# A two-block network on one core: ScalarE makes the rounded high part of the weighed activations

## The chip, the cores and the metric

The kernel runs on one core of a Trainium2 chip. The metric is the device time of one execution in microseconds; three executions were timed and one more was profiled.

## The reference

Two blocks follow each other on 256 tokens of 1024 features in float32. The first has two layers with gated feed-forward networks, a short convolution and attention. The second has two layers of a mixer, a cross attention and a retrieval layer of 16384 single-neuron experts. The change lies in the last of these:

```python
def retrieve(args):
    hc, ic, gc = args
    u = jnp.take(expert_u, ic, axis=0)
    a = jnp.einsum('cd,chkd->chk', hc, u)
    w = gc * jax.nn.gelu(a, approximate=False)
    return jnp.einsum('chk,chkd->cd', w, jnp.take(expert_v, ic, axis=0))
```

Here `ic` are the experts that a token chose and `gc` their gates.

## The kernel before

**Streamed units.** All weights come from HBM in units of 128 rows x 1024 columns. SyncE loads a unit into one of four `raw` slots (`issue`, L385 to L391). ScalarE copies it to `high`, rounded to the f32r type (`refill`, L954 to L963), VectorE makes `low` = raw - high (`low_parts`, L1336 to L1342; in the first part of a layer of block two GpSimd does, L492 to L501), and TensorE forms each product in three matmuls (`product3`, L526 to L530): low x high, high x high and high x low. SyncE issues the next load into a slot when `low_ready` says that its low part is made. ScalarE refills `high` of a slot when `unit_used` says that TensorE has used the unit.

**The retrieval layer.** The kernel does not gather experts. It goes over all 16384, as 128 groups of 128. For each group j a unit of `expert_u` gives the products of all tokens with 128 experts, ScalarE applies Gelu, and the result (128 experts x 256 tokens) is stored to memory in pairs of groups (`acts_spill`). Meanwhile the gates are spread to a dense table `weight_of` with one 128 x 256 tile for each group. Then comes the **output stage**, 128 units of `expert_v`, one for each group, twice in the program (once in each of two layers). For each:

- SyncE loads the activations of two groups back into `acts_in`, two slots of two groups (`acts_load`, L457 to L461, and the loop L470 to L476).
- VectorE multiplies them by `weight_of` (`weigh`, L1826 to L1833): once into `weighed_hi` (f32r), once into `weighed` (f32), and then subtracts for `weighed_lo`. There are two buffers of each, so unit m+2 is weighed when TensorE has used unit m.
- VectorE makes `low` of the streamed unit that ScalarE just refilled, four units ahead.
- TensorE runs 12 matmuls of 512 columns (`output`, L917 to L926), adding into four banks.

The order on each engine is written out by hand. In VectorE's loop (L1841 to L1846) a step is

```python
wait("unit_used")
weigh(m + 2, i * 4 + (m + 2))
low_parts(1)
```

and in SyncE's loop, four weights and two loads of activations a trip,

```python
for n in range(4):
    issue(io["experts"][i * 4 + (layer * 256 + (NK + 8 + n))])
    if n % 2:
        acts_load(i * 2 + (3 + n // 2), 1 - n // 2)
```

Each `issue` here waits for the `low_ready` of the unit four ahead of it in the stream, and the `acts_load` behind it is held back by that. ScalarE does nothing in this stage but refills (L1282, L1283).

Of the kernel before, what the change touches and what calls it, by code (L numbers as in the profile page):

```python
# [22 lines left out]
KD = D // P  # L23
# [18 lines left out]
UNITS_2 = UNITS_ROUTED + 2 * 128  # L42
# [8 lines left out]
PH, PK, NK = 8, 16, 128  # L51
# [35 lines left out]
    "best_ready": 1, "gate_exp": 1, "choice_ready": 1, "choice_flipped": 3, "picked_ready": 3,  # L87
    "hot_ready": GROUPS, "spread": GROUPS, "spread_copied": GROUPS,
    "spilled0": 8 * PAIRS, "spilled1": 8 * PAIRS, "acts_back0": 8 * PAIRS, "acts_back1": 8 * PAIRS,
    "gelu_done": NK, "weighted": NK,  # L90
    "rows_copied": 4, "rows_flipped": KD, "act_step": 6, "dve_step": 633, "high_ready": UNITS_2, "low_ready": UNITS_2,
    "split": 4 * KD + 2 * XH + 16, "scaled": 4 * KD,
}

# [21 lines left out]
@contextmanager  # L116
def repeat(eng, trips, tallies, per):

    start = {t.name: t.n for t in tallies}
    with eng.Fori(0, trips) as i:  # L120
        for t in tallies:
            if per.get(t.name):
                t.loops.append((i, per[t.name]))
        yield i
        went = {t.name: t.n - start[t.name] for t in tallies if t.n != start[t.name]}
        wanted = {name: per.get(name) for name in went}
        assert went == wanted, (went, wanted)
    for t in tallies:
        if per.get(t.name):
            t.loops.pop()  # L130
            t.n = start[t.name] + trips * per[t.name]


def two_blocks(nc, io):
# [4 lines left out]
    ALU, ACT, AX = mybir.AluOpType, mybir.ActivationFunctionType, mybir.AxisListType  # L139
    ctx = ExitStack()  # L140
    with ctx:
# [5 lines left out]
        def sem(name):  # L147
            sems[name] = ctx.enter_context(nc.semaphore(name))
            return sems[name]
# [39 lines left out]
        def arena(first=0):  # L189
            return Area(arena_at + first, arena_cols - first)  # L190
# [3 lines left out]
        acts_in = acts_area.take("acts_in", 4 * TOK, b=4)  # L194
# [83 lines left out]
        weight_of = arena().take("weight_of", NK * TOK, j=NK)  # L278
# [10 lines left out]
        weighed = hot_area.take("weighed", 2 * TOK, b=2)  # L289
        weighed_hi = hot_area.take("weighed_hi", 2 * TOK, f32r, b=2)  # L290
# [39 lines left out]
        unit_used = sem("unit_used")  # L330
        for name in [
            "mod_used_pe",
            "mod_used_dve",
            "late_full0", "late_full1",
            "late_used",
            "high_ready",
            "low_ready",
            "split",
            "mem_loaded", "mix_loaded",
            "x2_stored", "x2_back",  # L340
            "cond_ready",
            "mod_added",
            "vectors_ready",
            "squared", "summed", "rooted", "scaled", "normed",
            "activated",
            "product_ready",
            "residual_added",
            "conv_done",
            "evacuated",

            "head_summed", "head_rooted", "head_normed", "head_turned", "head_ready",


            "score_ready", "max_ready", "exp_ready", "prob_ready", "flipped", "flip_copied", "pv_ready", "o_copied",


            "z_ready", "z_copied", "soft_ready", "stick_in", "stick_summed", "stick_arg", "stick_exp", "broken", "broken_o",

            "ret_scored", "ret_decayed", "ret_o",
            "mixed_ready", "mean_ready", "centred",  # L360

            "best_ready", "gate_exp", "choice_ready", "choice_flipped", "picked_ready",


            "hot_ready", "spread", "spread_copied",
            "spilled0", "spilled1", "acts_back0", "acts_back1",

            "gelu_done", "weighted", "rows_copied", "rows_flipped",
            "act_step", "dve_step",
            "out_ready", "out_stored",  # L370
        ]:
            sem(name)
        S = sems
# [573 lines left out]
        def _(act):  # L947
            T = tallies()
            all_t = list(T.values())

            def wait(name, k=1):
                act.wait_ge(S[name], T[name].next(k))

            def refill():  # L954

                n = T["unit_used"].n - 1
                slot, value = n % SLOTS, 16 * (n // SLOTS + 2)
                for reg, per in T["unit_used"].loops:
                    assert per % SLOTS == 0
                    value = reg * (per // SLOTS * 16) + value  # L960
                act.wait_ge(raw_full[slot], value)
                act.activation(high[:, slot * UNIT:(slot + 1) * UNIT], raw[:, slot * UNIT:(slot + 1) * UNIT], ACT.Copy)\  # L962
                    .then_inc(S["high_ready"], 1)  # L963

            def used(k=1):
                for n in range(k):
                    wait("unit_used")
                    refill()
# [154 lines left out]
            with repeat(act, 2, all_t, PER_LAYER) as layer:  # L1123
# [155 lines left out]
                for n in range(2):  # L1279
                    T[f"spilled{n}"].next(16)  # L1280

                with repeat(act, NK // 4, all_t, {"unit_used": 4}):  # L1282
                    used(4)  # L1283
                act.dma_start(x2, x2_dram).then_inc(S["x2_back"], 16)
                for s in range(2):
                    for half in range(2):
# [7 lines left out]
        def _(dve):  # L1294
            T = tallies()
            all_t = list(T.values())

            def wait(name, k=1):
                dve.wait_ge(S[name], T[name].next(k))

            def mark(ins):

                ins.then_inc(S["dve_step"], 1)
                T["dve_step"].next()

            def settle():
                dve.wait_ge(S["dve_step"], T["dve_step"].value())

            def hold():

                dve.memset(idle[:, 13:14], 0.0)
# [20 lines left out]
            def lower(lo, whole, hi):  # L1332

                return dve.tensor_tensor(lo, whole, hi.bitcast(f32), ALU.subtract)  # L1334

            def low_parts(units):  # L1336

                for _ in range(units):
                    slot = T["high_ready"].n % SLOTS
                    col = slice(slot * UNIT, (slot + 1) * UNIT)  # L1340
                    wait("high_ready")
                    lower(low[:, col], raw[:, col], high[:, col]).then_inc(S["low_ready"], 1)  # L1342
# [274 lines left out]
            with repeat(dve, 2, all_t, PER_LAYER) as layer:  # L1617
# [208 lines left out]
                def weigh(m, j):  # L1826
                    if m % 2 == 0:
                        wait(f"acts_back{m // 2 % 2}", 16)
                    b = m % 2
                    for out in (weighed_hi[:, b, :], weighed[:, b, :]):  # L1830
                        mark(dve.tensor_tensor(out, acts_in[:, m % 4, :], weight_of[:, j, :], ALU.mult))
                    settle()
                    lower(weighed_lo[:, b, :], weighed[:, b, :], weighed_hi[:, b, :]).then_inc(S["weighted"], 1)  # L1833

                T["spread_copied"].next(GROUPS)
                dve.wait_ge(S["spread_copied"], T["spread_copied"].value(2))
                T["unit_used"].next(NK)
                weigh(0, 0)
                weigh(1, 1)
                hold()  # L1840
                with repeat(dve, NK // 4 - 1, all_t, {"unit_used": 4, "dve_step": 8, "high_ready": 4,  # L1841
                                                      "acts_back0": 16, "acts_back1": 16}) as i:
                    for m in range(4):
                        wait("unit_used")
                        weigh(m + 2, i * 4 + (m + 2))
                        low_parts(1)  # L1846
                for m in range(4):
                    wait("unit_used")
                    if m < 2:
                        weigh(m + 2, NK - 2 + m)  # L1850
                wait("x2_back", 16)
                for k in range(KD):
                    wait("rows_flipped")
# [144 lines left out]
```

## Time and profile before

| what | value |
|---|---|
| median of 3 runs | 4208.53 us (4201.95 to 4208.83) |
| the profiled execution, its own time | 4202.58 us |
| its span, first to last instruction | 4200.8 us |
| TensorE matmuls busy | 3903.5 us (93%) |
| TensorE weight loads busy | 3434.5 us (82%) |
| VectorE busy | 2788.6 us (66%) |
| ScalarE busy | 1610.0 us (38%) |
| GpSimd busy | 639.1 us (15%) |
| mean granted clock of TensorE | 0.969 |

Busy time is the union of an engine's instructions; matmuls are pipelined, so a busy TensorE need not be at its peak. The span is what the engines' instructions cover, and the execution's time lies 1.8 us above it.

### The profile page before, as it was taken

To read this page: it belongs to the slowest core of one execution; us is meant where nothing else is said; L and a number is where in the kernel's file an instruction comes from. 1 tells how busy PE (TensorE), PEld (TensorE's weight loads), DVE (VectorE), ACT (ScalarE), POOL (GpSimd) and SP (SyncE) were. 2 spreads that over 40 slices of the span, in tenths; PEclk is the share of its full clock that TensorE was granted. 3 is DMA by queue.
4 is the path that set the end of the run, shared out by engine and by line. 5 is a ranking of instruction groups with operands and counts; after the bars stand their busy time and mean duration, and the time that the engine had idled before them with its cause. 6 is when DMAs were issued, how large, how long until landed. Compare 5 with 4: busy or idle time off the path is not lost.

```text
span 4200.8 us, 67215 instructions
## 1 busy us (share of the span) xinstructions
PE 3903.5 (93%) x22908; PEld 3434.5 (82%) x22908; DVE 2788.6 (66%) x4610; ACT 1610.0 (38%) x2223; POOL 639.1 (15%) x252
## 2 busy tenths in 40 slices
PE   7999999999999859988899999999888899999998
PEld 5888777886888639977789999888677799998886
DVE  6766767685844456626258777888434397778886
ACT  3222322223222424445344444333354444444333
POOL 0000000000000000055468000000255482000000
PEclk9999999999999989999999999999899999999999
DMA  6554434453532304543246556677533355556775
GB/s 230 167 167 146 150 100 150 136 184 111 178 108 85 100 5 148 183 165 112 95 151 199 188 189 195 229 242 239 171 121 128 106 195 189 188 187 214 243 241 188
DMA packets 203566, 685.34 MB, mean 163 GB/s; under 512 B 22528, under 2 KB 24704, under 8 KB 193920
## 3 DMA queue, kind: packets, MB, share of 16 engines
q1 hardware_dynamic: 174592, 573.45, 42.1%
q10 hardware_dynamic: 28800, 109.59, 7.2%
q8 instruction: 106, 1.74, 0.2%
q14 instruction: 68, 0.56, 0.0%
HBM read 646.25 MB, written 36.70 MB: 163 GB/s over the span
## 4 chain that ended last, share of the span: by engine, by line
PE 70%; issue 13%; POOL 10%; DVE 5%; ACT 0%; POOLq 0%; DMA 0%; SPq 0%; DVEq 0%; ACTq 0%
PE bank L528 22%; PE bank L530 22%; PE bank L529 21%; POOL low L495 10%; PE bank L895 1%; PE bank L894 1%; PE bank L567 1%; DVE h L1324 1%; DVE h_lo L1508 1%; DVE bank L1318 0%; DVE qk_squares L1568 0%; PE bank L640 0%; PE bank L682 0%; PE bank L656 0%; DVE low L1334 0%
## 5 line engine op out<-in xcount | busy, mean ns | idle before, releaser
L962 ACT ACTIVATE high<-raw 128x1024 fp32r<-128x1024 f32 x1044 | 1099.7, 1057 | 1277.8 <-PE bank L530 1055.8
L528 PE MATMUL bank<-h_lo,high 128*128 128x256 f32 (+1 forms) x4432 | 1425.8, 322 | 103.5 <-DVE h_lo L1508 52.0
L529 PE MATMUL bank<-h_hi,high 128*128 128x256 f32 (+1 forms) x4432 | 1404.6, 317 | 0.0
L530 PE MATMUL bank<-h_hi,low 128*128 128x256 f32 (+1 forms) x4432 | 1403.7, 317 | 0.0
L495 POOL TENSOR_TENSOR low<-raw,high 128x1024 fp32r<-128x1024 f32 x248 | 638.9, 2586 | 2852.6 <-ACT high L962 2851.9
L1334 DVE TENSOR_TENSOR low<-raw,high 128x1024 fp32r<-128x1024 f32 x796 | 957.7, 1220 | 158.8 <-ACT high L962 156.7
L528 PEld LDWEIGHTS bank<-h_lo,high 128*128 128x128 f32 x4432 | 859.4, 194 | 180.3 <-issue 59.6
L530 PEld LDWEIGHTS bank<-h_hi,low 128*128 128x128 f32 x4432 | 860.3, 194 | 50.3
L529 PEld LDWEIGHTS bank<-h_hi,high 128*128 128x128 f32 x4432 | 862.0, 194 | 48.2
L528 PE MATMUL bank<-low,weighed_hi 128*128 128x512 f32 x1024 | 399.7, 390 | 4.1 <-DVE weighed_lo L1334 4.1
L530 PE MATMUL bank<-high,weighed_lo 128*128 128x512 f32 x1024 | 399.2, 390 | 0.0
L529 PE MATMUL bank<-high,weighed_hi 128*128 128x512 f32 x1024 | 399.0, 390 | 0.0
L1411 DVE CUSTOM_DVE_ANT_0 late_junk<-late_raw,cond_rows 128x1024 f32<-128x1024 f32 x256 | 313.4, 1224 | 6.7
L528 PE MATMUL bank<-up_lo,high 128*128 128x512 f32 (+1 forms) x768 | 280.4, 365 | 4.8 <-DVE low L1334 2.7
L529 PE MATMUL bank<-up_hi,high 128*128 128x512 f32 (+1 forms) x768 | 280.2, 365 | 0.0
L530 PE MATMUL bank<-up_hi,low 128*128 128x512 f32 (+1 forms) x768 | 280.2, 365 | 0.0
L1234 ACT ACTIVATE acts_out<-bank 128x256 f32<-128x256 f32 x256 | 98.2, 384 | 456.7 <-PE bank L530 456.6
L528 PEld LDWEIGHTS bank<-low,weighed_hi 128*128 128x128 f32 x1024 | 192.7, 188 | 45.1 <-POOL low L495 4.5
L529 PEld LDWEIGHTS bank<-high,weighed_hi 128*128 128x128 f32 x1024 | 192.7, 188 | 40.4
L530 PEld LDWEIGHTS bank<-high,weighed_lo 128*128 128x128 f32 x1024 | 192.5, 188 | 39.9
L1377 DVE SCALAR_TENSOR_TENSOR x<-bank,mod,x 128x256 f32 (+1 forms) x136 | 60.7, 480 | 227.8 <-PE bank L530 225.5
L1360 DVE TENSOR_TENSOR up_hi<-act_out,bank 128x512 f32 (+3 forms) x88 | 54.7, 621 | 221.3 <-PE bank L530 221.3
(260 smaller groups left out, 4417.9 us busy)
## 6 DMA issues: line engine op xcount, KB each, us to landing
raw<-in_experts SPq DMA_DIRECT2D x516, 512.0 KB, 3.3
raw<-in_w SPq DMA_DIRECT2D x176, 512.0 KB, 3.8
late_raw<-in_mod_late ACTq DMA_DIRECT2D x64, 1024.0 KB, 4.8
acts_spill<-acts_out ACTq DMA_DIRECT2D x128, 256.0 KB, 3.6
acts_in<-acts_spill SPq DMA_DIRECT2D x128, 256.0 KB, 3.5
raw<-in_w_in SPq DMA_DIRECT2D x56, 512.0 KB, 3.2
raw<-in_w SPq DMA_DIRECT2D x64, 384.0 KB, 3.2
raw<-in_w SPq DMA_DIRECT2D x64, 320.0 KB, 3.6
```

What stands on the lines that cost most here:

```text
L495: pool.tensor_tensor(low[:, col], raw[:, col], high[:, col].bitcast(f32), ALU.subtract)\
L528: pe.matmul(out, a[0], b[1], start=start, stop=False, **more)
L529: pe.matmul(out, a[0], b[0], start=False, stop=False, **more)
L530: return pe.matmul(out, a[1], b[0], start=False, stop=stop, **more)
L567: mm = pe.matmul(ps[6][:, 0:cols.stop - cols.start], ones, sq[:, k, cols], start=(k == 0), stop=(k == KD - 1))
L894: pe.matmul(out, hot_gated[:, g % 2, 0, q, :], second, start=True, stop=False)
L962: act.activation(high[:, slot * UNIT:(slot + 1) * UNIT], raw[:, slot * UNIT:(slot + 1) * UNIT], ACT.Copy)\
L1234: act.activation(acts_out[:, j % 4, :], ps[j % 2][:, 0:TOK], ACT.Gelu).then_inc(S["gelu_done"], 1)
L1334: return dve.tensor_tensor(lo, whole, hi.bitcast(f32), ALU.subtract)
L1360: mark(dve.tensor_tensor(up_hi[:, j, cols], a, b, ALU.mult))
L1377: ins = dve.scalar_tensor_tensor(out=x1[:, j, c], in0=ps[4 + o][:, n0:n0 + TOK], scalar=mod[:, bass.ds(j * 2 + col, 1)], in1=x1[:, j, c], ...
L1411: dve.tensor_tensor_reduce(out=late_junk, in0=late_raw[:, (2 * slot + u) * UNIT:(2 * slot + u + 1) * UNIT], in1=cond_rows[:, stream, :], s ...
```

## The change

ScalarE makes `weighed_hi` by copying `weighed` to f32r; VectorE forms the product once. `weigh` is split in two: `weigh` makes the product and signals `product_weighed`, and `weigh_rest` waits for ScalarE's `weighed_high` and subtracts. In VectorE's loop `low_parts(1)` stands between the two, and the third weighing stands ahead of the loop, where it has no `low_parts`.

```diff
     "gelu_done": NK, "product_weighed": NK, "weighed_high": NK, "weighted": NK,
-                with repeat(act, NK // 4, all_t, {"unit_used": 4}):
-                    used(4)
+                def weighed_high(b):
+
+                    wait("product_weighed")
+                    act.activation(weighed_hi[:, b, :], weighed[:, b, :], ACT.Copy).then_inc(S["weighed_high"], 1)
+
+                weighed_high(0)
+                weighed_high(1)
+                with repeat(act, NK // 4 - 1, all_t, {"unit_used": 4, "product_weighed": 4}):
+                    for m in range(4):
+                        weighed_high(m % 2)
+                        used()
+                for m in range(4):
+                    if m < 2:
+                        weighed_high(m % 2)
+                    used()
...
                 def weigh(m, j):
                     if m % 2 == 0:
                         wait(f"acts_back{m // 2 % 2}", 16)
+                    dve.tensor_tensor(weighed[:, m % 2, :], acts_in[:, m % 4, :], weight_of[:, j, :], ALU.mult)\
+                        .then_inc(S["product_weighed"], 1)
+
+                def weigh_rest(m):
                     b = m % 2
-                    for out in (weighed_hi[:, b, :], weighed[:, b, :]):
-                        mark(dve.tensor_tensor(out, acts_in[:, m % 4, :], weight_of[:, j, :], ALU.mult))
-                    settle()
+                    wait("weighed_high")
                     lower(weighed_lo[:, b, :], weighed[:, b, :], weighed_hi[:, b, :]).then_inc(S["weighted"], 1)
...
-                weigh(0, 0)
-                weigh(1, 1)
+                for m in range(2):
+                    weigh(m, m)
+                for m in range(2):
+                    weigh_rest(m)
+                wait("unit_used")
+                weigh(2, 2)
+                weigh_rest(2)
                 hold()
...
-                    for m in range(4):
+                    for m in range(3, 7):
                         wait("unit_used")
-                        weigh(m + 2, i * 4 + (m + 2))
+                        weigh(m, i * 4 + m)
                         low_parts(1)
-                for m in range(4):
-                    wait("unit_used")
-                    if m < 2:
-                        weigh(m + 2, NK - 2 + m)
+                        weigh_rest(m)
+                wait("unit_used")
+                weigh(NK - 1, NK - 1)
+                weigh_rest(NK - 1)
+                wait("unit_used", 2)
```

The first place is VectorE at the start of the output stage's loop, in the order of the kernel before: the `hold` ahead of the loop and the loop's first step, which weighs unit 2.

```order
L1311 MEMSET idle 128x1
L120 UNCONDITIONAL_BRANCH
L120 ISA
L1299 ISA [waits unit_used]
L1831 ISA [waits acts_back1]
L1831 TENSOR_TENSOR weighed_hi<-acts_in,weight_of 128x256
L1831 TENSOR_TENSOR weighed<-acts_in,weight_of 128x256
L1307 ISA
L1334 TENSOR_TENSOR weighed_lo<-weighed,weighed_hi 128x256 [waits dve_step]
L1299 ISA
L1334 TENSOR_TENSOR low<-raw,high 128x1024 [waits high_ready]
```

The same place in the changed kernel. Its first rows weigh unit 2 ahead of the loop, and the loop's first step weighs unit 3.

```order
L1842 TENSOR_TENSOR weighed<-acts_in,weight_of 128x256 [waits acts_back1,unit_used]
L1312 REGISTER_ALU
L1347 TENSOR_TENSOR weighed_lo<-weighed,weighed_hi 128x256 [waits weighed_high]
L1324 MEMSET idle 128x1
L120 UNCONDITIONAL_BRANCH
L120 ISA
L1842 ISA [waits unit_used]
L1842 TENSOR_TENSOR weighed<-acts_in,weight_of 128x256
L1312 ISA
L1347 TENSOR_TENSOR low<-raw,high 128x1024 [waits high_ready]
L1312 ISA
L1347 TENSOR_TENSOR weighed_lo<-weighed,weighed_hi 128x256 [waits weighed_high]
```

The first `low` of the loop stood in the step of unit 2, and stands now in the step of unit 3; the low part of the weighed tile moved behind it.

The second place is ScalarE in its loop of the same stage, from the first step on, before:

```order
L961 ISA [waits unit_used]
L962 ACTIVATE high<-raw 128x1024 [waits raw_full0]
L952 ISA
L962 ACTIVATE high<-raw 128x1024 [waits raw_full1,unit_used]
L952 ISA
L962 ACTIVATE high<-raw 128x1024 [waits raw_full2,unit_used]
```

and in the changed kernel:

```order
L1285 ACTIVATE weighed_hi<-weighed 128x256 [waits product_weighed]
L952 ISA
L961 ISA [waits unit_used]
L962 ACTIVATE high<-raw 128x1024 [waits raw_full0]
L952 REGISTER_ALU
L1285 ACTIVATE weighed_hi<-weighed 128x256 [waits product_weighed]
L952 ISA
L962 ACTIVATE high<-raw 128x1024 [waits raw_full1,unit_used]
```

Each refill of `high` has a copy of the weighed tile ahead of it now.

The third place is SyncE in its loop of the stage, the first half of a trip; before and now it is the same:

```order
L390 ISA [waits low_ready]
L390 DMA raw<-in_experts 128x1024
L389 ISA
L390 ISA [waits low_ready]
L390 DMA raw<-in_experts 128x1024
L460 ISA
L461 ISA [waits spilled1]
L461 DMA acts_in<-acts_spill 128x512
```

Nothing moved here; the load of activations stands behind the second weights' wait for `low_ready`, as before.

## Rows read from the trace of the kernel before

**Rows 1.** Page, the chain that ended last, by engine
```profile
PE 70%; issue 13%; POOL 10%; DVE 5%; ACT 0%; POOLq 0%; DMA 0%; SPq 0%; DVEq 0%; ACTq 0%
```

**Rows 2.** Windows: us, busy of PE, PEld, DVE, ACT, POOL; PEclk; DMA; GB/s
```profile
1240.00:1380.00 140.00, 140.00 (x619) 116.01 (x618) 57.10 (x69) 35.72 (x38) 0.00 (x0) 1.00 0.31 94
...
3900.00:4000.00 100.00, 100.00 (x443) 82.81 (x442) 85.24 (x148) 39.32 (x37) 0.00 (x0) 1.00 0.71 240
```

**Rows 3.** Groups, 3832 to 4172 us: busy us, mean ns | idle before, releasers
```profile
L962 ACT ACTIVATE high<-raw 128x1024 fp32r<-128x1024 f32 x125 | 132.8, 1063 | 207.0 <-PE bank L530 207.0
...
L1831 DVE TENSOR_TENSOR weighed_hi<-acts_in,weight_of 128x256 fp32r<-128x256 f32 x125 | 53.2, 425 | 46.2 <-PE bank L530 45.7 <-DMA acts_in<-acts_spill 0.5
```

**Rows 4.** Time line of VectorE: start us, duration us, engine, line, operation [idle before]
```profile
3900.43 0.43 DVE L1831 TENSOR_TENSOR weighed_hi<-acts_in,weight_of 128x256 fp32r<-128x256 f32 x1 [0.50 <-PE bank L530]
3900.78 0.42 DVE L1831 TENSOR_TENSOR weighed<-acts_in,weight_of 128x256 f32<-128x256 f32 x1
3901.23 0.42 DVE L1334 TENSOR_TENSOR weighed_lo<-weighed,weighed_hi 128x256 fp32r<-128x256 f32 x1
3901.57 1.22 DVE L1334 TENSOR_TENSOR low<-raw,high 128x1024 fp32r<-128x1024 f32 x1
3903.02 0.43 DVE L1831 TENSOR_TENSOR weighed_hi<-acts_in,weight_of 128x256 fp32r<-128x256 f32 x1 [0.23 <-PE bank L530]
...
3905.88 0.43 DVE L1831 TENSOR_TENSOR weighed_hi<-acts_in,weight_of 128x256 fp32r<-128x256 f32 x1 [0.50 <-DMA acts_in<-acts_spill]
```

**Rows 5.** Time line of SyncE's queue, the same stretch
```profile
3897.58 2.92 SPq L390 DMA_DIRECT2D raw<-in_experts  x2
3900.84 0.33 SPq L461 DMA_DIRECT2D acts_in<-acts_spill  x1
3903.02 2.92 SPq L390 DMA_DIRECT2D raw<-in_experts  x2
3906.14 0.33 SPq L461 DMA_DIRECT2D acts_in<-acts_spill  x1
```

**Rows 6.** Tile acts_in, its 61 loads from 3832 to 4172 us
```profile
DMA to landing us min/median/max: 2.6/3.5/4.9
```

**Rows 7.** Tile acts_in, its 62 loads from 2632 to 2965 us
```profile
DMA to landing us min/median/max: 2.8/3.4/4.5
```

**Rows 8.** Tile acts_in, the one load issued at 3900.84 us
```profile
DMA to landing us min/median/max: 4.9/4.9/4.9
```

**Rows 9.** Line L1003, ScalarE's copies to f32r: duration ns min/median/max
```profile
L1003 ACT ACTIVATE h_hi<-h x48: 416/417/420, 1811.8 to 3323.3; 128x256 fp32r<-128x256 f32 x48
```

**Rows 10.** Line L390, 124 loads of weights, 3832 to 4172 us
```profile
DMA to landing us min/median/max: 3.1/3.3/4.9
```

**Rows 11.** Tile acts_in, its loads from 2800 to 2850 us
```profile
DMA to landing us min/median/max: 3.2/3.4/3.8
```

**Rows 12.** Time line of TensorE: a unit's last matmul, the next one's first weights
```profile
3902.47 0.39 PE L530 MATMUL bank<-high,weighed_lo 128*128 128x512 f32 x1
3902.47 0.19 PEld L528 LDWEIGHTS bank<-low,weighed_hi 128*128 128x128 f32 x1
```

**Rows 13.** Time line at the first unit of layer 1's output stage
```profile
2630.19 0.43 DVE L1334 TENSOR_TENSOR weighed_lo<-weighed,weighed_hi 128x256 fp32r<-128x256 f32 x1
...
2630.78 0.19 PEld L528 LDWEIGHTS bank<-low,weighed_hi 128*128 128x128 f32 x1 [0.41 <-issue]
```

**Rows 14.** Time line of GpSimd at the end of that stage
```profile
2972.93 7.40 POOL L495 TENSOR_TENSOR low<-raw,high 128x1024 fp32r<-128x1024 f32 x3 [676.41 <-ACT high L962]
```

**Rows 15.** Time line of VectorE there, the last unit
```profile
2973.99 1.62 DVE L1831 TENSOR_TENSOR weighed_hi<-acts_in,weight_of 128x256 fp32r<-128x256 f32 x1 [1.41 <-PE bank L530]
2975.54 2.60 DVE L1831 TENSOR_TENSOR weighed<-acts_in,weight_of 128x256 f32<-128x256 f32 x1
```

**Rows 16.** Waits of TensorE, 2632 to 2990 us: total, times, longest
```profile
PE bank L528 <- DVE weighed_lo L1334: 4.1, 1, 4.1
```

**Rows 17.** Tile acts_in, layer 2's last load, issued at 4159.9 us
```profile
DMA to landing us min/median/max: 2.6/2.6/2.6
```

More of the change, by code:

```diff
@@ L89 @@
     "spilled0": 8 * PAIRS, "spilled1": 8 * PAIRS, "acts_back0": 8 * PAIRS, "acts_back1": 8 * PAIRS,
-    "gelu_done": NK, "weighted": NK,
-    "rows_copied": 4, "rows_flipped": KD, "act_step": 6, "dve_step": 633, "high_ready": UNITS_2, "low_ready": UNITS_2,
+    "gelu_done": NK, "product_weighed": NK, "weighed_high": NK, "weighted": NK,
+    "rows_copied": 4, "rows_flipped": KD, "act_step": 6, "dve_step": 377, "high_ready": UNITS_2, "low_ready": UNITS_2,
     "split": 4 * KD + 2 * XH + 16, "scaled": 4 * KD,
@@ L366, in two_blocks @@
             "spilled0", "spilled1", "acts_back0", "acts_back1",
-            "gelu_done", "weighted", "rows_copied", "rows_flipped",
+            "gelu_done", "product_weighed", "weighed_high", "weighted", "rows_copied", "rows_flipped",
             "act_step", "dve_step",
@@ L1837, in _ @@
                 T["unit_used"].next(NK)
-                weigh(0, 0)
-                weigh(1, 1)
+                for m in range(2):
[5 more added lines that the diff above has]
+                weigh_rest(2)
                 hold()
-                with repeat(dve, NK // 4 - 1, all_t, {"unit_used": 4, "dve_step": 8, "high_ready": 4,
+                with repeat(dve, NK // 4 - 1, all_t, {"unit_used": 4, "weighed_high": 4, "high_ready": 4,
                                                       "acts_back0": 16, "acts_back1": 16}) as i:
-                    for m in range(4):
+                    for m in range(3, 7):
                         wait("unit_used")
-                        weigh(m + 2, i * 4 + (m + 2))
+                        weigh(m, i * 4 + m)
                         low_parts(1)
-                for m in range(4):
-                    wait("unit_used")
-                    if m < 2:
-                        weigh(m + 2, NK - 2 + m)
+                        weigh_rest(m)
[3 more added lines that the diff above has]
+                wait("unit_used", 2)
                 wait("x2_back", 16)
```

## The prediction, made before the change was run

> **What bounds the kernel now.** I read the page first, then the stretches, the groups of one stretch, its waits and its time line. The chain that ended last is mostly TensorE [rows 1]. The change touches one stage, which runs once per layer: the 128 output units, at 2631 to 2984 us and 3827 to 4174 us of the span. In it TensorE is busy all the time at full clock, and starts 443 matmuls of 512 columns in 100 us, so 0.2257 us apart; a unit has 12, so 2.71 to 2.72 us, a pair of units 5.44 us. A stage where VectorE is busy 41% of the time instead of 85% has the same pace (619 in 140 us, 0.2262) [rows 2]. So VectorE's traffic does not slow the matmuls, and in this stage nothing is gained by relieving VectorE as such: it already has idle time left, 46 us in 125 units, and ScalarE 207 us [rows 3].
>
> What matters is what VectorE releases. [Rows 4] show two of its steps; call m the unit being weighed. A step starts 0.16 us (odd m) or 0.30 us (even m) after TensorE's unit m-2 ends. An even step also waits for its pair of activations to come back from memory. The step then runs high part, product, low part of the weighed tile (0.35, 0.45 and 0.34 us apart), then 1.22 us of the streamed weights' `low`. That `low` frees a raw slot: SyncE issues the next weights 0.24 us after its end (3902.79 to 3903.02) and behind every second one, 0.53 or 0.67 us later, the load of the next pair of activations [rows 5]. (The two raw issues of a line that says x2 with 2.92 us begin at its start and 0.33 us before its end.) So the load of 3900.84 follows the raw issue of 3900.17, and that the `low` of the odd step before; it serves the even step of 3905.88. Issued at 0.41 us into an even step, it has 5.0 us of room. It lands after 3.4 or 3.5 us in the median [rows 6, 7]. The one outlier of 4.9 us lands at 3905.74 [rows 8], and VectorE starts 0.14 us later: the only wait for this load, and a proof that I pair load and step rightly.
>
> **The change, part by part.**
> VectorE loses one of two products, about 0.35 to 0.45 us a unit. TensorE waits for none of this, as above: worth 0 us. If TensorE were not the cover, it would be worth at most 0.45 x 256 = 115 us.
> ScalarE gains 256 copies of 128x256 from f32 to f32r. The same form costs 0.416 us elsewhere [rows 9]. With the refill of 1.06 us it makes 1.5 of 2.72 us: hidden. It starts when the product ends (0.42 us into the step) and is done at about 0.9 us; VectorE wants it at 1.49 us (product 0.35, `low` 1.22 less 0.08 of overlap). 0 us again. The refill now begins some 0.8 us later, but its `low` is only taken one step later, and raw data lands in 3.3 us [rows 10] of more than 6 us of room: no wait.
> The order of VectorE is the part with a price. The third weighing, of unit 2, is moved ahead of the loop without a `low`. Each step of the loop then does product, `low`, rest, and its `low` is the one that stood in the step before. So the `low` that releases the activations of pair k+1 no longer ends ahead of the even step of pair k; it ends inside it, after that step's product. A ring arises, from one even step to the next:
> product to `low` 0.35, `low` 1.22, to the raw issue 0.24, to the load's issue 0.60 (mean of 0.53 and 0.67) [rows 4, 5]; landing 3.45 [rows 6, 7]; to VectorE's start 0.14 [rows 8]. Sum 6.00 us.
> TensorE's pair takes 5.44 us. The room for the load falls from 5.0 us to about 3.0 (5.44 less 1.57, 0.24, 0.60): less than the landing. TensorE has only two weighed buffers, so the excess of 0.56 us reaches it in every pair. SyncE's loop issues 60 such loads a layer (the first three pairs and the last are released otherwise): 120 x 0.56 = 67 us.
> I take 3.45 us between the medians of the two layers. The ends are the least and the most of a quiet stretch with a raw transfer ahead of each load, 3.2 and 3.8 us [rows 11]: rings of 5.75 and 6.35 us, 37 and 109 us.
> The Trainium skill speaks against this edit: "DMA: Bandwidth & Descriptors", Rules for kernel authors, has transfers issued early and their semaphore waited for late, so that the fixed cost is hidden; here the issue moves about 2 us later and the wait stays. The trace of before shows only the early side.
> A second, shorter ring: the weighed low part now comes last. It is ready at 0.30 + 0.35 + 1.14 + 0.43 = 2.22 us after the unit m-2 ended. TensorE fetches the next unit's first weights 0.39 us ahead of the end of a unit (3902.47 against 3902.86) [rows 12], so at 2.33 us, and starts 0.16 us after VectorE's last write [rows 13]: 2.38 us, late by 0.05 us in even steps (0.13 us if `low` and rest don't overlap). It was ready at about 1.55 us before. In the first ring this disappears in the longer wait; alone it costs 6 to 17 us.
> At the end of layer 1, GpSimd starts on the next layer's weights while VectorE weighs the last unit, and VectorE's two products take 1.62 and 2.60 us instead of 0.42; TensorE waits 4.1 us [rows 14, 15, 16]. One of the two is gone, and GpSimd's second `low` must wait for a refill that now stands behind ScalarE's copy. Between 0 and -4.1 us; I take -3, nearer to the wait's full size since two things relieve it. Layer 2 has no such wait.
> **Sum:** +67 - 3 = +64 us. The profiled execution took 4202.6 us, which would make 4266.6; the median of the runs, 4208.5, lies 0.14% above it and gives 4272.5. I forecast **4272 us**. A measurement of this kernel can tell about 0.2% (8.4 us) from no change.
>
> **Rivals.**
> A, not slower: the load lands in 2.6 us. For it: the last load of a layer, which has no raw transfer ahead, took 2.6 us [rows 17]. The point is 5.44 - 2.55 = 2.89 us; below that the ring is hidden. Only the short ring and the layer's end stay, +6 - 3: 4212 us (4222 with 17). Against it: all loads of the ring have 512 KB issued 0.6 us ahead of them, and the least of the quiet stretch is 3.2 us; the raw transfer ahead stays.
> The Trainium skill, same page, Anatomy of one DMA, gives 2.0 us plus bytes at 436 GB/s (for GpSimd's path), which is 2.6 us for 256 KB: with this the ring would be 5.15 us and the change free. The trace agrees for the lone load and not for those behind weights.
> B, faster: neither ring binds, and the end of layer 1 gives back up to 4.1 us: 4204 us. To be faster by more than 8.4 us, TensorE's pace itself would have to rise, which [rows 2] speak against.
> C, slower still: the next weights are issued about 1.4 us after the load (2.2 to 2.3 us now), because the odd step comes early after a stalled even one, and they share the engines: landing 3.8 us or more, 4314 us and beyond. For it: the 4.9 us outlier. Against: the weights issued later stand behind in the same queue.
> D, TensorE's clock is granted lower with the new gaps than the full speed of [rows 2]. The ring sets the pace, so TensorE may slow by 10% (5.44 to 6.00 us a pair) before it shows, and a slower TensorE closes its own gaps: worth nothing beside the ring unless it falls further.
> E, the `low` stays in its own step: then it would wait for product, copy and refill, and the pair would take near 7.1 us, +215 us. The order excludes it, since unit 2 is weighed without a `low`.
>
> **How the numbers follow.** The long ring with a landing of 3.1 to 3.8 us: 0.75. C: 0.09. A: 0.13, of which 0.10 within 0.2%. B: 0.03, counted as faster although most of it would read as no change. Slower 0.87, same 0.10, faster 0.03. The range leaves out A and B: from 4225 (landing 3.1 us gives +22, and 6 us less if the runs come out like the profiled one) to 4320 (3.8 us, with a little of C).
>
> **What would show it.** Right: VectorE's product waits for the activations in about every second unit, near 0.5 us each, 50 to 70 us in all; TensorE's first matmul of even units waits for the weighed low part, as much again; even steps 6.0 us apart; the load issued 2.3 to 2.5 us into the even step, landing 3.3 to 3.5 us later; ScalarE's copies near 0.42 us with nobody waiting long for them; the 4.1 us wait at the end of layer 1 down to about 1 us. Wrong: TensorE busy throughout the stage with 443 matmuls in 100 us (A or B), or a wait for the copy instead of for the load.

## The result, and the profile after

| kernel | median | runs |
|---|---|---|
| before | 4208.15 us | 4201.95 to 4208.83, 4 runs |
| changed | 4274.17 us | 4271.05 to 4275.53, 4 runs |

The ratio is 1.0159, with a 95% interval of 1.0142 to 1.0177: slower by 66 us, where 64 were forecast. The profiled execution of the changed kernel took 4275.53 us, its span is 4273.7 us.

First the windows of the output stages in the changed kernel (the columns are those of [rows 2]):

```profile
2700.00:2800.00 100.00, 95.61 (x402) 73.72 (x400) 61.93 (x99) 45.00 (x66) 0.00 (x0) 1.00 0.63 220
3900.00:4000.00 100.00, 94.91 (x400) 73.44 (x399) 61.80 (x99) 45.20 (x66) 0.00 (x0) 1.00 0.63 219
```

TensorE starts 400 to 402 matmuls in 100 us, where it started 443 [rows 2]. A pair of units has 24, so it takes 6.0 us instead of 5.44. The granted clock is still 1.00: no part of the loss is a slower clock. VectorE is busy 62% of the time instead of 85%: it did get its relief, and it idles.

The waits of the changed kernel from 2640 to 3000 us say for what (total us, times, longest):

```profile
DVE weighed L1842 <- DMA acts_in<-acts_spill: 129.6, 59, 3.2
PEld bank L528 <- DVE low L1347: 42.8, 58, 1.6
PE bank L528 <- DVE weighed_lo L1347: 17.5, 48, 1.2
```

VectorE waits for the load of activations once a pair; before it did so once in the whole stage [rows 3, 8]. The total of 129.6 us is not the loss, since it counts from the end of VectorE's previous instruction, and most of it was idle time before as well. The loss is read from the length of the stage. Tile `weighed_lo` shows it for layer 1 and then layer 2: the two times behind the durations are the starts of the first unit's third matmul and of the last unit's last one. In the kernel before:

```profile
L530 PE MATMUL bank<-high,weighed_lo x512: 388/389/632, 2631.5 to 2985.0; 128*128 128x512 f32 x171
...
L530 PE MATMUL bank<-high,weighed_lo x512: 388/389/397, 3826.9 to 4174.5; 128*128 128x512 f32 x171
```

These are 353.5 and 347.6 us. In the changed kernel:

```profile
L530 PE MATMUL bank<-high,weighed_lo x512: 388/389/398, 2632.6 to 3017.4; 128*128 128x512 f32 x171
...
L530 PE MATMUL bank<-high,weighed_lo x512: 388/389/398, 3864.8 to 4247.2; 128*128 128x512 f32 x171
```

These are 384.8 and 382.4 us: 31.3 us more in layer 1 and 34.8 us in layer 2, together 66.1 us, where the medians differ by 66.0. The two traces as a whole differ by more, 72.9 us (spans of 4273.7 and 4200.8): the profiled execution before was one of the shortest of its kernel, that of the changed kernel the longest. The other 6.8 us lie outside the stages, 5.5 of them between the two, where TensorE's longer wait for x at the end of layer 1 is 1.1. The rest no run explains. The timed executions of the kernel before are as far apart, 6.9 us.

The ring that the prediction describes stands in VectorE's time line, here over one pair:

```profile
3976.62 0.43 DVE L1842 TENSOR_TENSOR weighed<-acts_in,weight_of 128x256 f32<-128x256 f32 x1 [2.69 <-DMA acts_in<-acts_spill]
3976.96 1.22 DVE L1347 TENSOR_TENSOR low<-raw,high 128x1024 fp32r<-128x1024 f32 x1
3978.10 0.42 DVE L1347 TENSOR_TENSOR weighed_lo<-weighed,weighed_hi 128x256 fp32r<-128x256 f32 x1
3978.43 0.42 DVE L1842 TENSOR_TENSOR weighed<-acts_in,weight_of 128x256 f32<-128x256 f32 x1
...
3982.66 0.43 DVE L1842 TENSOR_TENSOR weighed<-acts_in,weight_of 128x256 f32<-128x256 f32 x1 [2.34 <-DMA acts_in<-acts_spill]
```

and in SyncE's queue:

```profile
3973.83 4.92 SPq L390 DMA_DIRECT2D raw<-in_experts  x2
3978.94 0.33 SPq L461 DMA_DIRECT2D acts_in<-acts_spill  x1
3980.22 4.57 SPq L390 DMA_DIRECT2D raw<-in_experts  x2
```

Product at 3976.62, `low` until 3978.18, weights issued at 3978.42 (the end of the x2 line, less 0.33), activations at 3978.94, 2.32 us into the step. The next even step starts at 3982.66, 6.04 us after the first. The chain from 3970 to 3990 us consists of the parts of this ring alone, and no matmul is in it:

```profile
by line: DMA acts_in<-acts_spill 53.5%; DVE low L1347 24.6%; issue 8.3%; SPq L390 7.0%; DVE weighed L1842 2.2%; DVEq L1312 1.9%; DVEq L1842 1.5%; SPq L461 1.3%; SPq L460 0.9%
```

The landing of these loads in each layer's stage:

```profile
DMA to landing us min/median/max: 3.2/3.4/4.3
```

```profile
DMA to landing us min/median/max: 3.1/3.4/4.2
```

The first is for 2640 to 2980 us, the second for 3900 to 4230 us. The landing has not changed [rows 6, 7]. What changed is the time at which the load is issued.

### The profile page after: what moved, and what is told of

Same layout as the page of the kernel before. It is cut to its first block, busy times and chain, and to the rows that moved or that the text cites. A ratio compares the mean times of both kernels' runs of the same rounds, so it can differ in the third digit from the quotient of the medians.

```text
span 4273.7 us, 67403 instructions
## 1 busy us (share of the span) xinstructions
PE 3943.6 (92%) x22908; PEld 3428.3 (80%) x22908; DVE 2668.2 (62%) x4354; ACT 1689.0 (40%) x2479; POOL 638.9 (15%) x252
## 4 chain that ended last, share of the span: by engine, by line
PE 54%; issue 14%; POOL 10%; DMA 10%; DVE 8%; SPq 2%; DVEq 1%; ACT 0%; POOLq 0%; ACTq 0%
PE bank L528 16%; PE bank L530 16%; PE bank L529 16%; POOL low L495 10%; DMA acts_in<-acts_spill 10%; DVE low L1347 4%; PE bank L895 1%; SPq L390 1%; PE bank L894 1%; PE bank L567 1%; DVE h L1337 1%; DVE h_lo L1521 1%; DVE bank L1331 0%; DVE qk_squares L1581 0%; PE bank L640 0%
## 5 line engine op out<-in xcount | busy, mean ns | idle before, releaser
L528 PE MATMUL bank<-low,weighed_hi 128*128 128x512 f32 x1024 | 412.1, 402 | 36.7 <-DVE weighed_lo L1347 34.6
L528 PEld LDWEIGHTS bank<-low,weighed_hi 128*128 128x128 f32 x1024 | 192.0, 188 | 124.7 <-DVE low L1347 86.4
L1842 DVE TENSOR_TENSOR weighed<-acts_in,weight_of 128x256 f32<-128x256 f32 x256 | 110.2, 431 | 286.7 <-DMA acts_in<-acts_spill 260.3
L1285 ACT ACTIVATE weighed_hi<-weighed 128x256 fp32r<-128x256 f32 x256 | 107.0, 418 | 420.7 <-DVE weighed L1842 420.7
```

Source lines behind the costliest of these rows:

```text
L528: pe.matmul(out, a[0], b[1], start=start, stop=False, **more)
L1285: act.activation(weighed_hi[:, b, :], weighed[:, b, :], ACT.Copy).then_inc(S["weighed_high"], 1)
L1842: dve.tensor_tensor(weighed[:, m % 2, :], acts_in[:, m % 4, :], weight_of[:, j, :], ALU.mult)\
```

## The experiments

The theory is the ring: product, `low`, the issue of weights, the issue of activations, their landing, the next product. The main rival is the copy chain: VectorE's weighed low part now waits for ScalarE, and TensorE for that.

### 1. The load ahead of the second weights

```diff
-    issue(io["experts"][...])
     if n % 2:
         acts_load(i * 2 + (3 + n // 2), 1 - n // 2)
+    issue(io["experts"][...])
```

> The changed kernel, with SyncE's load of a pair of activations ahead of the second weights' issue instead of behind it, so that the low part of one unit earlier releases it. Ring theory: the load gets about 5.6 us of room, more than the landing of 3.5, and the 66 us go, but for what the short ring (unit used, product, low, weighed low part) costs: 4205 to 4222 us, VectorE waits for the activations near 0 us instead of 258. Rival, the copy chain: TensorE waits for the weighed low part because ScalarE's copy stands in its chain; the load has nothing to do with it and the time stays at 4274 us.

4206.51 us, 0.9999 of the kernel before (0.9990 to 1.0008). Two DMA issues changed places in SyncE's loop, ScalarE's copy and VectorE's order stayed, and the whole loss is gone. The copy chain falls as the cause. The load now stands behind the wait for the `low` of one unit earlier; its landing is still 3.3 us in the median from 2700 to 2960 us. VectorE waits for no activations any more from 2640 to 2970 us; it waits for TensorE again, as before:

```profile
DVE weighed L1842 <- PE bank L530: 101.9, 121, 1.5
```

### 2. The load first behind the same wait

```diff
 sp.wait_ge(S["low_ready"], unit.value(1 - SLOTS))
+if between:
+    between()
 sp.dma_start(raw[...], src).then_inc(raw_full[n % SLOTS], 16)
```

`between` is the load of activations, which stood behind the weights.

> The changed kernel, with the load of activations issued behind the same wait as before but ahead of the 512 KB of weights instead of behind them. Ring theory: the ring loses 0.6 us between the two issues and the landing falls to the 2.6 us of a load with nothing ahead of it, 1.57 + 0.24 + 2.6 + 0.14 = 4.55 us, below TensorE's 5.44; only the short ring stays: 4205 to 4222 us, as in the first run. If it stays near 4274 us, the weights ahead of the load are not part of its landing time. Copy-chain rival: 4274 us.

4207.91 us, 1.0002 (0.9993 to 1.0011). Here the load's trigger is as late as in the changed kernel, and only what stands ahead of it in the queue is different. Its landing, 2700 to 2960 us:

```profile
DMA to landing us min/median/max: 2.5/2.7/3.6
```

2.7 us instead of 3.4: the 512 KB issued 0.6 us ahead cost this load 0.7 us of landing, and 0.6 us of issue. Without both the ring takes 1.57 + 0.24 + 2.7 + 0.14 = 4.65 us and hides behind TensorE's 5.44. The run does not part the two: by the same sum, a ring that loses the 0.6 us of issue alone takes 5.4 us, which is just hidden as well.

### 3. Control: the same swap in the kernel before

> Control: the kernel before with the same swap of the two issues. Both theories: TensorE waits for nothing there, so no change, 4204 to 4212 us; if this gains, the gain of the second run is partly the swap's own.

4206.39 us, 1.0000 (0.9991 to 1.0009). The swap of experiment 2 gains nothing by itself, though it shortens the landing to 2.6 us here too. The swap of experiment 1 was not tried in the kernel before.

### 4. The weighed low part ahead of the streamed one

To the kernel of experiment 1:

```diff
 weigh(m, i * 4 + m)
-low_parts(1)
 weigh_rest(m)
+low_parts(1)
```

> The first run's kernel, with the weighed low part made ahead of the streamed weights' low part again. Short-ring theory: the weighed low part is ready at 1.7 us after the unit two earlier ended instead of 2.2, TensorE needs it at 2.33, so the 6 to 17 us of the short ring go: 4202 to 4208 us, 5 to 15 us under the first run. Rival: 2.2 us is in time as well, and the two kernels take the same time within 3 us. A second rival: VectorE now waits about 0.2 us for the copy in every step and its step of 2.5 us plus that becomes the bound: over 4215 us.

4203.21 us, 0.9991 (0.9982 to 1.0000), 3.3 us under experiment 1. The windows from 2700 to 2800 us, first of experiment 1 and then of this one:

```profile
2700.00:2800.00 100.00, 100.00 (x441) 82.37 (x440) 69.87 (x111) 50.66 (x74) 0.00 (x0) 1.00 0.71 241
```

```profile
2700.00:2800.00 100.00, 100.00 (x443) 82.81 (x442) 73.13 (x111) 50.66 (x74) 0.00 (x0) 1.00 0.72 241
```

441 matmuls against 443. Over both stages, measured as above, experiment 1 takes 350.2 and 349.1 us, this one 348.2 and 347.5, 3.6 us less. Of these 0.4 are TensorE's wait for the last weighed low part of layer 1 (0.8 us, then 0.4), so the short ring costs about 3.2 us. It was real, and smaller than the expected 5 to 15. VectorE waits 0.48 us for the copy in every step, and it has the room for that.

### 5. The order alone

The kernel before, with VectorE making both products and the steps in the change's order:

```diff
-weigh(m + 2, i * 4 + (m + 2))
+weigh(m, i * 4 + m)          # m from 3 on: both products
 low_parts(1)
+weigh_rest(m)                # weighed_lo
```

> The order of the change alone: VectorE still makes the high part itself (both products), ScalarE makes no copy, but the streamed low part stands between the products and the weighed low part and one step later, as in the change. Ring theory: the ring is that of the changed kernel plus the second product, 0.35 us: 6.0 + 0.35 = 6.35 us a pair, 120 x 0.91 = 109 us over the kernel before: about 4315 us, slower than the changed kernel by 40 us though ScalarE's copy is gone. Copy-chain rival: without the copy the loss is gone, 4208 us.

4324.94 us, 1.0280 (1.0263 to 1.0297). Without any copy on ScalarE the kernel loses 119.5 us, against the 4205.46 of its own comparison. This parts the two theories most clearly: the copy chain forecast no loss. From 2700 to 2800 us of it:

```profile
2700.00:2800.00 100.00, 88.65 (x372) 68.34 (x371) 68.91 (x127) 33.08 (x32) 0.00 (x0) 1.00 0.58 200
```

372 matmuls are 6.45 us for a pair, where 6.35 was expected. VectorE starts `low` 0.68 us after the first of its two products (2803.01 and 2803.69) instead of 0.34, so the second product accounts for 0.34 us. The loads land after 3.5 us in the median, in both layers, where the changed kernel has 3.4, and that is about the 0.1 us that is left.

### 6. The copy alone

The changed kernel with VectorE's loop weighing unit m+2 again, so that the `low` stands in its own step (product, low, rest). The diff shows the loop; the units ahead of it and behind it follow suit.

```diff
-for m in range(3, 7):
+for m in range(4):
     wait("unit_used")
-    weigh(m, i * 4 + m)
+    weigh(m + 2, i * 4 + (m + 2))
     low_parts(1)
-    weigh_rest(m)
+    weigh_rest(m + 2)
```

> ScalarE's copy with the streamed low part in its own step, where it stood before: product, low, rest in each step. The low part then waits for product, copy and refill. Ready at 3.1 us, the weighed low part at 3.45 us after the product starts; with 0.16 us to TensorE, 3.11 us for a unit and 0.2 us back, two units take about 6.9 us instead of 5.44: 128 x 1.5 = 190 us, near 4400 us, and VectorE waits for ScalarE's refill, not for the activations. If it takes 4274 us or less, moving the streamed low part was needless.

4383.16 us, 1.0420 (1.0402 to 1.0437): 178 us more, where 190 were expected. The wait is the expected one, 2640 to 2970 us:

```profile
DVE low L1347 <- ACT high L962: 137.7, 96, 1.4
```

So with each copy ahead of its refill on ScalarE, the streamed low part had to move by a step; what the change overlooks is what that low part releases.

### 7. Rest before low, without moving the load

The changed kernel with the edit of experiment 4, and SyncE's order left alone.

> The changed kernel with the weighed low part ahead of the streamed low part, and SyncE's order left as it is. Ring theory: the streamed low part starts at about 1.3 us of the even step instead of 0.35, so the ring is 6.0 + 0.95 = 6.95 us: 120 x 1.5 = 181 us over the kernel before, near 4385 us, although TensorE gets the weighed low part of a step earlier. A theory that puts the loss on the late weighed low part expects the opposite: 4208 us.

4384.10 us, 1.0428 (1.0411 to 1.0445), where 4385 was expected. The same edit that gained 3 us in experiment 4 costs 110 us here. VectorE's time line shows the longer way from the product to `low`:

```profile
2799.77 0.42 DVE L1842 TENSOR_TENSOR weighed<-acts_in,weight_of 128x256 f32<-128x256 f32 x1 [2.35 <-DMA acts_in<-acts_spill]
2800.68 0.43 DVE L1347 TENSOR_TENSOR weighed_lo<-weighed,weighed_hi 128x256 fp32r<-128x256 f32 x1 [0.48 <-ACT weighed_hi L1285]
2801.02 1.22 DVE L1347 TENSOR_TENSOR low<-raw,high 128x1024 fp32r<-128x1024 f32 x1
...
2806.49 0.43 DVE L1842 TENSOR_TENSOR weighed<-acts_in,weight_of 128x256 f32<-128x256 f32 x1 [1.87 <-DMA acts_in<-acts_spill]
```

`low` starts 1.25 us after the product instead of 0.34, and the even steps are 6.72 us apart here; over layer 2's stage of 439.1 us they are 6.97 on average (5.44 + 91.5 / 60).

### 8 and 9. The load of x early, with the copy and without

In experiment 4 a wait of 4 us at the end of layer 1 is gone, and its time lies only 3.4 us under that of the kernel before, at the edge of the interval. TensorE's waits there, 2960 to 3000 us, give the reason:

```profile
PE bank L938 <- DVE x L1875: 4.9, 1, 4.9
PE bank L938 <- ACT y_rows L1300: 3.2, 1, 3.2
PE bank L528 <- DVE weighed_lo L1347: 0.4, 1, 0.4
```

The wait for the weighed low part fell from 4.1 [rows 16] to 0.4 us, and that for x (1 MB that ScalarE loads back behind its last refill) rose from 1.2 to 4.9: issued at 2983.2 instead of 2985.5 us, this load takes 8.1 us to land instead of 4.8. In experiment 8, ScalarE issues this load ahead of its last four refills in the kernel of experiment 4; in experiment 9, in the kernel before.

```diff
+act.dma_start(x2, x2_dram).then_inc(S["x2_back"], 16)
...
-act.dma_start(x2, x2_dram).then_inc(S["x2_back"], 16)
```

> The fourth run's kernel (rest before low, load ahead of the second weights), with ScalarE's 1 MB load of x issued four units earlier, ahead of its last four refills. Theory: at the end of layer 1 the 3.7 us that TensorE no longer waits for the last weighed low part came back as a longer wait for x (4.9 us instead of 1.2), because that load now stands behind the next layer's weights; loaded early, both waits are gone. About 4.9 us of layer 1 and 1.5 us of layer 2 less than the fourth run: near 4197 us against 4206, 0.998 of the kernel before. Rival: the early 1 MB delays the next weights or activations and the time stays at 4203 us or rises.

> Control: the kernel before with the same early load of x. TensorE waits 1.2 and about 1.7 us for x there, so at most 3 us less: 4203 to 4206 us. Under the theory the distance between this and the eighth run is what the last unit's slow weighing beside GpSimd costs, 3 to 4 us. If this kernel gains as much as the eighth, the x load alone is behind it.

4197.82 us, 0.9981 (0.9972 to 0.9990), and 4198.29 us, 0.9980 (0.9971 to 0.9989). Experiment 8 came out as expected, the control did not: it gains as much. In its trace GpSimd and VectorE no longer meet at the end of layer 1. Their time lines there:

```profile
2978.05 9.35 POOL L495 TENSOR_TENSOR low<-raw,high 128x1024 fp32r<-128x1024 f32 x4 [679.21 <-ACT high L962]
```

```profile
2976.33 0.43 DVE L1832 TENSOR_TENSOR weighed_hi<-acts_in,weight_of 128x256 fp32r<-128x256 f32 x1 [1.41 <-PE bank L530]
2976.67 0.42 DVE L1832 TENSOR_TENSOR weighed<-acts_in,weight_of 128x256 f32<-128x256 f32 x1
2977.13 0.43 DVE L1335 TENSOR_TENSOR weighed_lo<-weighed,weighed_hi 128x256 fp32r<-128x256 f32 x1
```

The early 1 MB delays the next layer's weights, ScalarE's refill waits 4.96 us for them, and GpSimd starts 0.49 us after VectorE's last weighing, whose instructions take 0.42 us again instead of up to 2.60 [rows 15]. TensorE's wait for the weighed low part is gone by this one edit, and that for x is down to 0.2 us.

The control gains 8.5 us, where at most 3 were expected, because the early load removes the wait of 4.1 us too, and that wait had a second price. TensorE's time line in the kernel before, the last unit of layer 1, and its window from 2982 to 2983 us:

```profile
2980.74 0.49 PE L528 MATMUL bank<-low,weighed_hi 128*128 128x512 f32 x1 [4.07 <-DVE weighed_lo L1334]
...
2982.64 0.63 PE L530 MATMUL bank<-high,weighed_lo 128*128 128x512 f32 x1
2983.07 0.63 PE L528 MATMUL bank<-low,weighed_hi 128*128 128x512 f32 x1
...
2982.00:2983.00 1.00, 1.00 (x3) 0.80 (x3) 0.00 (x0) 0.00 (x0) 0.00 (x0) 0.50 0.92 348
```

Behind 4.1 us without a matmul the granted clock is 0.50, the 1.2 GHz level, for most of this unit, and matmuls start 0.43 us apart instead of 0.23. That costs 1.8 us more, and makes layer 1's stage 5.9 us longer than layer 2's (353.5 and 347.6). In experiment 9 both are 347.5:

```profile
L530 PE MATMUL bank<-high,weighed_lo x512: 388/389/397, 2633.8 to 2981.3; 128*128 128x512 f32 x171
```

These 6.0 us, and the waits for x that fell from 1.2 and 1.7 us to 0.2 each, are 8.5 us together, the whole gain. Experiments 8 and 9 are the fastest kernels of the study. They tie, so ScalarE's copy is worth nothing even in the best surroundings found for it.

## Why the prediction came out as it did

**The ring** was the cause, and its size was right: 0.56 us a pair forecast, 34.8 / 60 = 0.58 measured in layer 2, and about 0.61 in layer 1 (384.8 us, less 0.4 of waiting at its end, against layer 2's undisturbed 347.6 before). Its parts were read correctly: the load issued 2.3 us into the even step (2.3 to 2.5 forecast), landing after 3.4 us (3.45). Experiment 1 removes it by its trigger, with the landing as it was. Experiment 2 removes it by the place in the queue, which shortens both the issue and the landing. 5 and 7 lengthen it by a known amount.

**VectorE's lost product and ScalarE's copy, 0 us each:** held. With the ring out of the way the kernel stands at 0.9999 of the one before, and the copies take 0.42 us; in the changed kernel VectorE waits for them 1.9 us in all.

**Issue early, wait late.** The Trainium skill's rule to issue a DMA early and wait for it late ("DMA: Bandwidth & Descriptors", Rules for kernel authors) was what the prediction held against this edit, and the trace after agrees. Issued at 2.3 us into the step instead of 0.41, the load costs 66 us with the same landing.

**The short ring** was mis-sized: 6 to 17 us alone by the prediction, about 3.2 us by experiments 1 and 4. It took no part in the changed kernel's time, whose chain holds the long ring alone.

**The end of layer 1** was forecast at -3 us net. TensorE's largest wait for a weighed low part there is 0.4 us instead of 4.1 (1.3 us in four waits from 2985 us on), and with it goes the 1.8 us of slower clock behind that wait, which the prediction left out: 5.5 us back within the stage. TensorE's wait for x grew from 1.2 to 2.3 us, which the prediction did not mention either. Net that is -4.4 us. The prediction named what is relieved, and not what is late next or what the clock had taken.

**How near the number came** is in part luck. By the lengths of the stages the ring costs 36.8 + 34.8 = 71.6 us where 67 were forecast, and the end of layer 1 gives back 4.4 us where 3 were; the two errors partly cancel, and the medians differ by 66 us where 64 were forecast.

**Rival A** did not occur: the landing stayed at 3.4 us. Its landing was built in experiment 2 and reaches 2.7 us, below the 2.89 from which the ring hides, and the time falls to 4208 us, where A had 4212. But that run takes 0.6 us out of the issue as well, so the landing alone was never changed. The Trainium skill gives 2.0 us plus the bytes at 436 GB/s, measured on GpSimd's path ("DMA: Bandwidth & Descriptors", Anatomy of one DMA). That makes an estimate of 2.6 us for 256 KB, and SyncE's load agrees with it, with 2.7 us, once no weights are issued right ahead of it. Rival C did not occur: the next weights follow the load by 1.3 us and the landing stays at 3.4. Rival E was built as experiment 6 and lost 178 us, not 215. Rival D's clock did not move. B did not occur.

**The signs to look for:** the kind was right and one size was wrong. I expected VectorE's waits for activations to be near 0.5 us each, 50 to 70 us in all; they are 2.2 us each and 260 in all, because the idle time that VectorE always had in a pair is counted in them. TensorE's stalls, 86.4 us on its weight loads and 34.6 us on its matmuls, also add to more than the loss.

## What to carry to other kernels

Before moving an instruction, list what its completion releases, on every queue, and follow that round to the moved instruction itself; here 2 us of delay in the issue of a prefetch, tied to VectorE's order through SyncE's queue, used up its room. A cost that a step adds to a hidden ring is free up to the bound and then paid in full, in every round: compare the sum of the ring, not the instruction, with the bound. Relieving an engine that has idle time is worth nothing until the bound moves, and the repair was to issue a small urgent load ahead of a large patient one.

## What the runs showed that was not expected

- A 256 KB load lands in 3.4 us behind 512 KB issued 0.6 us ahead of it, and in 2.7 us when it goes first (2.6 in experiment 3). The weights that then stand behind it cost nothing: experiment 2 takes the time of the kernel before.
- GpSimd's subtraction on 128x1024 beside VectorE's on 128x256 stretches the latter from 0.42 us to 1.6 to 2.6 us [rows 15]. In the changed kernel and in experiments 1 and 2, VectorE's product ends 0.28 us after the GpSimd subtraction that it meets, whether it began 0.2 or 0.7 us behind that one's start: it looks held back until the other is done, and not slowed. Starting GpSimd 5 us later (2978.05 against 2972.93) made VectorE's last weighing three times 0.42 us, and TensorE's wait of 4.1 us vanished.
- A 1 MB load that seems to be in nobody's way can be the next bound: in experiment 4 TensorE's wait ahead of it fell by 3.7 us, and the wait for it rose by 3.7 us.
- A wait of TensorE can cost more than its length: behind 4.1 us of waiting the last unit ran at a granted clock of 0.50 and took 1.8 us longer. Where that wait is 0.8 us or less, its clock is 1.00 (experiments 1, 4 and 9).
